# DeltaNet scan: the two directions alternate in the 64-row and join products, and share out 32x32 tiles in levels two to four

### What does this kernel compute?

```
def _delta_update(s, w_i, u_i, kt_i, gl_i):
    v_new = u_i - jnp.einsum('bhcd,bhde->bhce', w_i, s)
    s_new = s * jnp.exp(gl_i)[..., None, None] + jnp.einsum('bhcd,bhce->bhde', kt_i, v_new)
    return s_new, v_new

def gated_delta_chunked(q, k, v, log_g, beta, state0):
...
    a_mat = jnp.where(strict, jnp.einsum('bhncd,bhnsd->bhncs', kb, k) * decay, 0.0)
    lhs = a_mat + jnp.eye(c_, dtype=a_mat.dtype)
    rhs = jnp.concatenate([kb * jnp.exp(g_cum)[..., None], v * beta], axis=-1)
    wu = lax.linalg.triangular_solve(lhs, rhs, left_side=True, lower=True)
...
    o_f, _ = gated_delta_chunked(q, k, v, lg[0], bt[0], s_f)
    o_b, _ = gated_delta_chunked(_flip_t(q), _flip_t(k), _flip_t(v), _flip_t(lg[1]), _flip_t(bt[1]), s_b)
```

### What was edited?

In `x1`, `off`, `x2`, `a` and `b` the loop over heads is now the outer and the loop over directions the inner one, so that consecutive products lie on different tiles of the array; both directions' waits stand ahead of the first product. In levels two to four `y` and `u` are joined in the same way, and the second direction's products take the tiles two block columns away (`partner`) from the diagonal that the first keeps. Its `step` then lies two blocks off, and its `upper` is written so by two half transposes in place of one. Level 1 stays as it was. Each direction's signal is on its product of the last head.

```
+        def partner(q, n_):
+
+            return blocks32[(n_ + 2 * q) % 4]
...
+                    if what == "y" and lv > 1 and q:
+                        for q_ in range(2):
+                            pe.wait_ge(sems[f"u_lower{q_}"], nth(f"u_lower{q_}", 4 * s_ + lv - 1))
+                        for h in range(H):
+                            for q_ in range(2):
+                                for n_, r in enumerate(blocks32):
+                                    m = pe.matmul(ps[partner(q_, n_), 2 + q_, of32(h)], sc[q_]["atm"][s_ % 2][r, lv, of32(h)], sc[q_]["lower"][r, h, :],
+                                                  start=True, stop=True, skip_group_check=True)
+                                if h == H - 1:
+                                    m.then_inc(sems[f"u_ymm{q_}"], tally(f"u_ymm{q_}"))
...
+                    if what == "u" and lv > 1 and q:
+                        for q_ in range(2):
+                            pe.wait_ge(sems[f"u_ysb{q_}"], nth(f"u_ysb{q_}", 4 * s_ + lv))
+                            pe.wait_ge(sems[f"u_upper{q_}"], nth(f"u_upper{q_}", 4 * s_ + lv - 1))
+                        for h in range(H):
+                            for q_ in range(2):
+                                for n_, r in enumerate(blocks32):
+                                    far = partner(q_, n_)
+                                    m = pe.matmul(ps[r, q_, of32(h)], sc[q_]["upper"][far, h, :], sc[q_]["step"][far, h, :],
+                                                  start=False, stop=(lv == 4), skip_group_check=True)
...
                     if what == "a":
                         for q_ in range(2):
                             pe.wait_ge(sems[f"u_lower{q_}"], nth(f"u_lower{q_}", 4 * s_ + 4))
-                            for h in range(H):
+                        for h in range(H):
+                            for q_ in range(2):
...
-                    if what == "x1":
-                        pe.wait_ge(sems[f"u_r{q}"], nth(f"u_r{q}", s_ + 1))
-                        pe.wait_ge(sems[f"u_inv{q}"], nth(f"u_inv{q}", (2 - q) * (s_ + 1)))
+                    if what == "x1" and q:
+                        for q_ in range(2):
+                            pe.wait_ge(sems[f"u_r{q_}"], nth(f"u_r{q_}", s_ + 1))
+                            pe.wait_ge(sems[f"u_inv{q_}"], nth(f"u_inv{q_}", (2 - q_) * (s_ + 1)))
                         for h in range(H):
-                            m = pe.matmul(tail[have, of(h)], inv[have, h, :], b["r"][have, of(h)], start=True, stop=True, skip_group_check=True)
-                        m.then_inc(sems[f"u_tmm{q}"], tally(f"u_tmm{q}"))
+                            for q_ in range(2):
+                                rows = blocks64[q_]
+                                m = pe.matmul(ps[rows, 4 + q_, of(h)], sc[q_]["inv"][rows, h, :], sc[q_]["r"][rows, of(h)],
+                                              start=True, stop=True, skip_group_check=True)
+                                if h == H - 1:
+                                    m.then_inc(sems[f"u_tmm{q_}"], tally(f"u_tmm{q_}"))
...
-                        dve.transpose(flat(b["upper"]), flat(b["lower"])).then_inc(sems[f"u_upper{q}"], tally(f"u_upper{q}"))
+                        if q and lv < 4:
+                            for g in range(2):
+                                m = dve.transpose(flat(b["upper"][blocks64[1 - g]]), flat(b["lower"][blocks64[g]]))
+                        else:
+                            m = dve.transpose(flat(b["upper"]), flat(b["lower"]))
+                        m.then_inc(sems[f"u_upper{q}"], tally(f"u_upper{q}"))
```

More of the change, by code:

```diff
@@ L1256, in dn_scan @@
                         m.then_inc(sems[f"u_umm{q}"], tally(f"u_umm{q}"))
[L1257 to L1264, removed]
+                    if what == "y" and lv > 1 and q:
[8 more added lines that the diff above has]
+                                    m.then_inc(sems[f"u_ymm{q_}"], tally(f"u_ymm{q_}"))
+                    if what == "y" and lv == 1:
+                        pe.wait_ge(sems[f"u_staged{q}"], nth(f"u_staged{q}", 2 * s_ + 2))
+                        if s_ and q == 1:
+                            pe.wait_ge(sems["u_inv0"], nth("u_inv0", 2 * s_))
+                            pe.wait_ge(sems["u_inv1"], nth("u_inv1", s_))
                         for h in range(H):
@@ L1268, in dn_scan @@
                         m.then_inc(sems[f"u_ymm{q}"], tally(f"u_ymm{q}"))
-                    if what == "u":
+                    if what == "u" and lv == 1:
                         pe.wait_ge(sems[f"u_ysb{q}"], nth(f"u_ysb{q}", 4 * s_ + lv))
-                        if lv > 1:
-                            pe.wait_ge(sems[f"u_upper{q}"], nth(f"u_upper{q}", 4 * s_ + lv - 1))
                         for h in range(H):
                             for r in blocks32:
-                                upper = atm[r, 0, of32(h)] if lv == 1 else b["upper"][r, h, :]
-                                m = pe.matmul(pair[r, of32(h)], upper, b["step"][r, h, :], start=False, stop=(lv == 4), skip_group_check=True)
+                                m = pe.matmul(pair[r, of32(h)], atm[r, 0, of32(h)], b["step"][r, h, :], start=False, stop=False, skip_group_check=True)
                         m.then_inc(sems[f"u_umm{q}"], tally(f"u_umm{q}"))
+                    if what == "u" and lv > 1 and q:
[9 more added lines that the diff above has]
+                                if h == H - 1:
+                                    m.then_inc(sems[f"u_umm{q_}"], tally(f"u_umm{q_}"))
                     if what == "a":
@@ L1310, in dn_scan @@
                         for h in range(H):
-                            m = pe.matmul(tail[have, of(h)], inv[have, h, :], b["r"][have, of(h)], start=True, stop=True, skip_group_check=True)
-                        m.then_inc(sems[f"u_tmm{q}"], tally(f"u_tmm{q}"))
-                    if what == "off":
-                        pe.wait_ge(sems[f"u_x1{q}"], nth(f"u_x1{q}", s_ + 1))
-                        for h in range(H):
-                            m = pe.matmul(tail[off, 256 + h * 64:320 + h * 64], at_[have, h, off], b["vn"][have, of(h)], start=True, stop=True, skip_group_check=True)
-                        m.then_inc(sems[f"u_tmm{q}"], tally(f"u_tmm{q}"))
@@ L1318, in dn_scan @@
-                    if what == "x2":
-                        pe.wait_ge(sems[f"u_tv{q}"], nth(f"u_tv{q}", 4 * s_ + 2))
-                        for h in range(H):
-                            m = pe.matmul(tail[off, of(h)], inv[off, h, :], b["r"][off, of(h)], start=True, stop=True, skip_group_check=True)
-                        m.then_inc(sems[f"u_tmm{q}"], tally(f"u_tmm{q}"))
+                            for q_ in range(2):
+                                rows = blocks64[q_]
+                                m = pe.matmul(ps[rows, 4 + q_, of(h)], sc[q_]["inv"][rows, h, :], sc[q_]["r"][rows, of(h)],
+                                              start=True, stop=True, skip_group_check=True)
+                                if h == H - 1:
+                                    m.then_inc(sems[f"u_tmm{q_}"], tally(f"u_tmm{q_}"))
@@ new lines, in dn_scan @@
+                    if what == "off" and q:
+                        for q_ in range(2):
+                            pe.wait_ge(sems[f"u_x1{q_}"], nth(f"u_x1{q_}", s_ + 1))
+                        for h in range(H):
+                            for q_ in range(2):
+                                rows, far = blocks64[q_], blocks64[1 - q_]
+                                m = pe.matmul(ps[far, 4 + q_, 256 + h * 64:320 + h * 64], sc[q_]["at"][s_ % kept_back(q_)][rows, h, far],
+                                              sc[q_]["vn"][rows, of(h)], start=True, stop=True, skip_group_check=True)
+                                if h == H - 1:
+                                    m.then_inc(sems[f"u_tmm{q_}"], tally(f"u_tmm{q_}"))
@@ new lines, in dn_scan @@
+                    if what == "x2" and q:
+                        for q_ in range(2):
+                            pe.wait_ge(sems[f"u_tv{q_}"], nth(f"u_tv{q_}", 4 * s_ + 2))
+                        for h in range(H):
+                            for q_ in range(2):
+                                far = blocks64[1 - q_]
+                                m = pe.matmul(ps[far, 4 + q_, of(h)], sc[q_]["inv"][far, h, :], sc[q_]["r"][far, of(h)],
+                                              start=True, stop=True, skip_group_check=True)
+                                if h == H - 1:
+                                    m.then_inc(sems[f"u_tmm{q_}"], tally(f"u_tmm{q_}"))
```

### What does the profiler show before the change?

How to read it: one execution, slowest core, us unless ns; L and a number is a source line. 1 busy time by engine, 2 the same in 40 slices (tenths; PEclk the granted TensorE clock), 3 DMA queues, 4 the chain that set the end, 5 groups by cost and what they waited for, 6 DMA issues and landing times.

```text
span 3913.7 us, 78656 instructions
## 1 busy us (share of the span) xinstructions
PE 3681.4 (94%) x33990; PEld 3034.6 (78%) x33990; DVE 1919.7 (49%) x3377; ACT 1100.0 (28%) x2490; POOL 991.9 (25%) x731
## 2 busy tenths in 40 slices
PE   6999999899899999999998999999899899999997
PEld 4667888677678888888886668888677678888885
DVE  3355556455565333333357454556354564444445
ACT  3454233344322111111114453252343231111111
POOL 1000100145114333333313000100254043434341
PEclk8999999899899999999998999999898899999999
DMA  4240000100100101010111120000100101111111
GB/s 185 87 173 33 23 23 14 68 4 4 45 22 33 44 32 43 32 43 32 43 41 76 65 108 23 23 12 22 51 4 4 54 33 54 43 54 43 49 48 54
DMA packets 30530, 180.54 MB, mean 46 GB/s; under 512 B 2592, under 2 KB 8224, under 8 KB 15136
## 3 DMA queue, kind: packets, MB, share of 16 engines
q1 hardware_dynamic: 28944, 173.66, 11.9%
q10 hardware_dynamic: 1296, 2.61, 0.2%
HBM read 167.87 MB, written 8.39 MB: 45 GB/s over the span
## 4 chain that ended last, share of the span: by engine, by line
PE 84%; DVE 7%; ACT 4%; issue 2%; DMA 1%; POOL 1%; ACTq 0%; DVEq 0%; POOLq 0%; SPq 0%
PE ps L1404 39%; PE ps L801 9%; PE ps L811 8%; PE ps L836 4%; PE ps L934 4%; PE ps L976 2%; PE ps L1267 2%; PE ps L1276 1%; PE ps L1241 1%; PE ps L1304 1%; PE ps L1331 1%; PE ps L1357 1%; PE ps L1019 1%; PE ps L845 1%; PE ps L1041 1%
## 5 line engine op out<-in xcount | busy, mean ns | idle before, releaser
L1404 PE MATMUL ps<-Yn_parts,ring_parts 128*128 128x512 f32 (+1 forms) x3888 | 798.7, 367 | 2.4 <-DVE Yn_parts L2673 2.1
L1404 PEld LDWEIGHTS ps<-Yn_parts,ring_parts 128*128 128x128 f32 x3888 | 671.0, 189 | 126.8 <-DVE Yn_parts L2673 5.4
L1404 PE MATMUL ps<-temp_parts,ring_parts 128*128 128x512 f32 (+1 forms) x2560 | 726.2, 369 | 5.0 <-DVE Hn_parts L2614 3.6
L2933 POOL TENSOR_TENSOR ring_parts<-ring,consts 128x2048 fp32r<-128x2048 f32 x62 | 286.6, 4623 | 1154.2 <-DMA ring<-in_ff 1154.2
L2561 DVE SCALAR_TENSOR_TENSOR Xn<-ps,mods,Xn 128x256 f32<-128x256 f32 (+1 forms) x364 | 251.7, 691 | 575.3 <-PE ps L1404 504.5
L1404 PEld LDWEIGHTS ps<-temp_parts,ring_parts 128*128 128x128 f32 x2560 | 464.8, 189 | 88.1 <-DVE Hn_parts L2614 4.1
L801 PE MATMUL ps<-ring_parts,Xn_parts 128*128 128x256 f32 x2560 | 506.8, 293 | 24.1 <-DVE Hn_parts L2172 16.2
L1404 PE MATMUL ps<-Hn_parts,ring_parts 128*128 128x512 f32 (+1 forms) x1280 | 471.6, 368 | 0.0
L801 PEld LDWEIGHTS ps<-ring_parts,Xn_parts 128*128 128x128 f32 x2560 | 419.1, 196 | 27.3 <-issue 22.6
L1976 ACT ACTIVATE Yn<-ps 128x256 f32<-128x256 f32 (+1 forms) x160 | 88.6, 554 | 1237.8 <-PE ps L1404 1237.8
L2672 DVE TENSOR_TENSOR Yn<-Yn 128x256 f32<-128x256 f32 (+1 forms) x160 | 180.5, 1128 | 400.9 <-ACT Yn_parts L1978 400.9
(11 more groups left out here) (333 smaller groups left out, 5146.2 us busy)
## 6 DMA issues: line engine op xcount, KB each, us to landing
ring<-in_ff SPq DMA_DIRECT2D x64, 1024.0 KB, 4.7
ring<-in_ada SPq DMA_DIRECT2D x22, 2048.0 KB, 9.1
ring<-in_halves SPq DMA_DIRECT2D x28, 1024.0 KB, 4.8
Xn<-in_x SPq DMA_DIRECT2D x1, 5120.0 KB, 14.8
Hn<-in_ada SPq DMA_DIRECT2D x2, 2048.0 KB, 20.8
Xn<-in_x SPq DMA_DIRECT2D x2, 2048.0 KB, 18.2
kept_x<-Xn SPq DMA_DIRECT2D x4, 1024.0 KB, 4.2
Xn<-kept_x SPq DMA_DIRECT2D x1, 4096.0 KB, 12.8
```

The lines of the kernel that those rows point to most:

```text
L1404: m = pe.matmul(ps[:, bank, 0:hi - lo], w[a][:, k, j * P:(j + 1) * P], x[b][:, k, lo:hi], start=(k == 0 and part == 0), stop=(k == k_n - 1 ...
L2933: link(TT(by(half_hi[s]), by(half[s]), spread(ones, 1, HALF // P), ALU.mult))
```

### How fast was the old version?

| what | value |
|---|---|
| time, median of 3 | 3918.88 us |
| span of the profiled execution | 3913.7 us |
| TensorE busy over the whole span | 3681.4 us (94%) |
| chain that ended last | TensorE 84%, VectorE 7%, ScalarE 4%, issue 2% |
| share of that chain at the lines of `y` and `u` (L1267, L1276) | 2% and 1% |
| scan of layer 1, 780 to 1012 us | TensorE busy 215.86 us, VectorE 118.87, ScalarE 97.47, GpSimd 113.50; granted clock 0.96 |
| scan of layer 2, 2790 to 3030 us | TensorE busy 218.03 us, VectorE 116.87, ScalarE 99.08, GpSimd 117.03; granted clock 0.93 |

### Faster or slower?

New time over old: 1.0104, so slower.

The changed kernel took 3954.76 us, the median of 4 runs (3950.22 to 3971.13), against 3918.34 us before (4 runs, 3917.51 to 3922.12): ratio 1.0104, 95% interval 1.0085 to 1.0122. It is slower by one per cent; 3911 us was forecast. The profiled execution took 3951.0 us with a span of 3949.2 us and a mean granted TensorE clock of 0.955 (0.967 before).

What follows compares the result with a forecast made beforehand. The prediction took TensorE's own instruction stream as the scan's bound. Its terms, -0.9 + 0.5 + 0.2 - 0.2 = -0.4 us a step, times 20 steps, gave -8 us: 3911 us, range 3895 to 3925.

Steps and rivals of the forecast that it cites:

- strongest way to slower: Joined waits cost 0.5 us at two places, 32x32 groups gain nothing: +0.3 us a step; slower by over 0.2%: 0.17.
- TensorE's own stream as the bound: First layer's scan: TensorE busy 215.86 of 232 us, so shorter products help except where it already waits for a copy.
- 0.9 us a step for the 64x64 products: x1, off, x2: directions on different tiles give back 0.28, 0.28 and 0.68 us; x1's part mostly lost.
- the wait at y of level 4: Between u of level 3 and y of level 4: both copies follow the joined products, 0.5 us lost a step.
- 0.2 us behind it: Gram product behind y of level 3: its exponent waits for ScalarE's later copies, 0.2 us added.
- a and b gave nothing: Shorter a and b give nothing: TensorE waits for the start transposes behind them anyway, 0.55 us at the second seed.
- the 0 to 0.1 us each that was counted: Six 32x32 groups on eight tiles: held by issue more than tiles, 0 to 0.1 us gained each, 0.2 us a step.

Runs made afterwards that it cites:

- the other tiles alone: Kernel before, with only the second direction's y and u of levels 2 to 4 moved two tile columns, with half transposes: 3916.43 us, ratio 1.0000.

### Why was the prediction wrong?

The forecast was 3911 us, a gain of 0.4 us in each of 20 steps (a step is one tile of 128 tokens); measured were 3954.76 us, one per cent slower than before.

**The main cause is TensorE's clock.** The change leaves TensorE idle for longer between and inside its groups, and the granted clock falls to its lower level, 1.2 GHz, for stretches of the scan. Of the scans' steps 14 were compared, seven in each layer. In seven of them the mean clock stayed at 0.98 or more (1 is 2.4 GHz), and those took 23.41 us, nearly the 23.21 us of such steps before; the other seven took 26.86 us. In these TensorE was busy for 23.87 us instead of 20.23 us with the same products, and idle for 2.99 us instead of 3.19 us: the time went into products that ran longer, not into waits. Of the 24.7 us that the 14 steps lost, 24.2 us lie in those seven (7 times 3.45 us). Over 93 executions of the ten kernels that were run 0.001 of mean clock goes with 2.57 us; the change brought the mean clock from 0.9656 to 0.9512, which is 37 us, and at equal clock it is 5 us behind (1 to 11 us, by the slope that is taken), both against 39 executions of the kernel before, of which the mean span is 3914 us. That the clock is a cause and not a companion was shown from the other side: with only two spare products a step taken out of the old kernel, 384 columns each, whose results nobody reads, TensorE's idle time in a step at full clock rose from 1.57 to 3.40 us, the mean clock fell to 0.9488, and the kernel took 3958.59 us, ratio 1.0115, as slow as the change; and with three spare products of 192 to 256 columns a step put into the changed kernel the idle time fell from 3.19 to 1.89 us, the mean clock rose to 0.9623, and the ratio went from 1.0104 to 1.0054. The forecast added durations as if each were paid at one clock, and so put the clock at nothing. That is the step that failed most, and its strongest way to slower, 3925 us by longer waits, had the same hole.

The Trainium skill tells the like of another kernel, one with bf16 products of 512 columns, in "TensorE: Matmul & The Clock Gate", section "A second HAM failure mode: psum-queue depth-cycling": "the PE micro-idles between MM groups frequently enough that HAM oscillates" between the two levels. This case's trace agrees in that: idle times of 1.55 and 0.56 us in one step, the clock at 0.93, 0.56 and 1.00 in three stretches of 10 us that follow one another.

**The gain that was counted didn't come, at any clock.** The prediction took TensorE's own stream as the bound, because it was busy for 215.86 of 232 us, and counted 0.9 us a step for the 64x64 products. They did shrink, from 0.96 to 0.68 us in x1 and off, and from twice 0.68 us to once in x2. But with these and the join products alone changed, the kernel took 1.0016 of before, and a step at full clock 23.28 us against 23.21. In such a step the work went down by 1.18 us and TensorE's idle time up by 1.25 us. That step of the prediction failed too. In six kernels, the old one and the changed one among them, a step at full clock took 23.07 to 23.41 us although TensorE was busy in it for anything from 20.00 to 21.94 us (in the other four it took 23.88 to 24.20 us at 21.55 to 21.99 us): less work did not make a shorter step. The profile names issue as the releaser of most of the idle time (2.25 us a step against 1.46 over all 14 steps): the engine's next products were not there yet, often in the middle of a group. In the changed kernel and in the old one these waits lie 126 or 127 TensorE records apart, or a multiple of that, and the queue of instructions moved one packet of 16 KB for 126 records. That points to the supply of instructions; no run varied it, so it is not shown.

**The wait that was counted came.** I counted 0.5 us for the wait at y of level 4 and 0.2 us behind it. The first went from 0.22 to 0.65 us, the second did not show; with the joined waits alone changed, a step at full clock was 0.67 us longer, and the kernel took 1.0043 of before.

**What was right.** a and b gave nothing behind the seed's wait, which stayed at 0.55 us. The 32x32 groups gain nothing by eight tiles, the lower end of the 0 to 0.1 us each that was counted: 64 records in 0.75 us both times, and the other tiles alone gave a ratio of 1.0000. "TensorEngine Tiling (Array Packing)" of the Trainium skill, section "Instruction Overhead", gives every product a fixed overhead and advises against taking a tiling factor from a dimension that is small already. The 0.75 us at 32 columns is in line with that; no run here varied the columns.

**What stays open** is which idle time lets the clock fall. With only y and u of levels two to four joined the kernel took 1.0078 of before, with only their waits joined and no alternation 1.0043, with the rest of the change alone 1.0016. By subtraction alternation, by which both results come late, would be the rest of the first figure, but the intervals of the first two meet (1.0053 to 1.0104 and 1.0027 to 1.0060), so this is not shown. And with spare work in the wait at y of level 4 the joined levels took no less (1.0081); with more behind the seeds too, the changed kernel's clock rose from 0.9512 to 0.9585 while the spare work took as much again. A single guilty gap was not found. Also, in the two profiled executions 7.7 us came back between the last step of the first scan and the first compared step of the second, mostly in code that the change doesn't touch; that is not explained.

### What carries over to other kernels?

Where TensorE's busy share is high but its products are small, price a change in two sums: the durations, and the idle time that it opens on TensorE, because here a step of some 23 us took 1.0 to 3.5 us more, by the kernel, where the clock had dropped. Before joining two independent chains into one group, look for the places where nothing stands between a product, its copy and the next product: there the chain pays the whole copy. A shorter product on the busiest engine is a gain only if its next instructions are there; read the issue waits inside the groups first.

### What did the runs show of the hardware?

Work that nobody reads can pay for itself: with two 384-column products a step, 1.7 us on the chain, the clock of the old kernel's scans is 1.00 and 0.98 in the compared stretches, and without them it is 0.84 in both (3920.96 us with them, 3958.59 us without). Even unchanged, the kernel's executions scatter along the clock: on three chips from 3900.5 us at a mean of 0.969 to 3929.3 us at 0.960, so a difference of half a per cent between two runs can be the clock's alone. At the lower clock not all work slows alike: eight 128x128 records took 2.08 us instead of 1.17, a 32x32 group of 64 records 0.88 us instead of 0.75. And in the first scan of the changed kernel TensorE stood still 21 times for 0.4 to 1.6 us, waiting for nothing that the profile shows and often in the middle of a group, each time 126 or 127 records, or a multiple of that, behind the last such stop.
